# Decay sums by a scan on DVE, and the head norm's halves added on GpSimd, in a gated-linear-attention layer

### Which function is being tuned?

```python
log_a = jax.nn.log_sigmoid(a_code @ w_alpha + b_alpha) / 16      # decay per token and key channel
# for each chunk of tokens, b counted from the chunk's start:
b = jnp.cumsum(ai, axis=2)                                       # cumulative log decay
decay = jnp.exp(jnp.where(causal, b_i - b_j, -jnp.inf))
scores = jnp.einsum('bhijk,bhjk->bhij', q_i * decay, k_j)
o = jnp.einsum('bhij,bhjv->bhiv', scores, v) + jnp.einsum('bhik,bhkv->bhiv', q * jnp.exp(b), state)
state = jnp.exp(b_last) * state + jnp.einsum('bhjk,bhjv->bhkv', k * jnp.exp(b_last - b), v)
...
o = rmsnorm(o, gla_head_norm)                                    # over the 256 value channels of a head
```

### Which lines change?

A1 swaps the operands of the gate product, so that gates come out with key channels on partitions and tokens along the free axis, in four matmuls of 128 columns. The logarithm is written in f32, in place. A2 replaces four matmuls with a triangle of ones by one DVE scan over 512 elements, cut at the four head borders by a mask `segm`; the two exponentials read its result `cum` from SBUF in place of PSUM. B_o gains a GpSimd addition of the two squared halves of each head, and B_norm sums the result with one matmul in place of two.

```diff
         def A1(c):
             zb, zb_b = zb2[c % 2]
-            lp, lp_b = lp2[c % 2]
             bz, bzb = psum()
-            S.mm([(bz[:], aT[:, c * 128:(c + 1) * 128], walpha[:], True, True)], [aT_b[c // 4], wa_b], [bzb])
+            S.mm([(bz[:, h * 128:(h + 1) * 128], walpha[:, h * 128:(h + 1) * 128], aT[:, c * 128:(c + 1) * 128], True, True)
+                  for h in range(4)], [aT_b[c // 4], wa_b], [bzb])
             S.op("act", lambda e: e.activation(out=zb[:], in_=bz[:], func=AF.Exp, scale=-1.0), [bzb], zb_b)
-            S.op("act", lambda e: e.activation(out=lp[:], in_=zb[:], func=AF.Ln, bias=1.0), zb_b, lp_b)
+            S.op("act", lambda e: e.activation(out=zb[:], in_=zb[:], func=AF.Ln, bias=1.0), [], zb_b)
 
         def A2(c):
-            lp, lp_b = lp2[c % 2]
+            zb, zb_b = zb2[c % 2]
...
-            bc, bcb = psum()
-            S.mm([(bc[:, h * 128:(h + 1) * 128], lp[:, h * 128:(h + 1) * 128], triB[:], True, True) for h in range(4)],
-                 lp_b + CB, [bcb])
-            S.op("act", lambda e: e.activation(out=eb[:], in_=v4(bc[:]), func=AF.Exp, scale=-1.0 / 16.0), [bcb], eb_b)
-            S.op("act", lambda e: e.activation(out=enb[:], in_=v4(bc[:]), func=AF.Exp, scale=1.0 / 16.0), [bcb], enb_b)
+            S.op("dve", lambda e: e.tensor_tensor_scan(
+                out=cum[:], data0=segm[:].rearrange("p a b -> p (a b)"), data1=zb[:], initial=0.0,
+                op0=ALU.mult, op1=ALU.add), zb_b + CB, cum_b)
+            S.op("act", lambda e: e.activation(out=eb[:], in_=v4(cum[:]), func=AF.Exp, scale=-1.0 / 16.0), cum_b, eb_b)
+            S.op("act", lambda e: e.activation(out=enb[:], in_=v4(cum[:]), func=AF.Exp, scale=1.0 / 16.0), cum_b, enb_b)
...
@@ B_o
             S.op("act", lambda e: e.activation(out=osq[:], in_=ov_, func=AF.Square), bank_b[0:2], osq_b)
+            oq = osq[:].rearrange("p (h v) i -> p h v i", v=2)
+            S.op("pool", lambda e: e.tensor_tensor(out=osm[:], in0=oq[:, :, 0, :], in1=oq[:, :, 1, :], op=ALU.add),
+                 osq_b, osm_b)
 
         def B_norm(c):
...
-            oq = osq[:].rearrange("p (h v) i -> p h v i", v=2)
-            S.mm([(v4(bn[:]), onesV[:], oq[:, :, vc, :], vc == 0, vc == 1) for vc in range(2)], osq_b + CB, [bnb])
+            S.mm([(v4(bn[:]), onesV[:], osm[:], True, True)], osm_b + CB, [bnb])
```

More of the change, by code:

```diff
@@ L228, in build_program @@
     triB = sb("triB", [128, 128], BF16)
+    segm = sb("segm", [128, 4, 128], BF16)
     onesD = sb("onesD", [128, 128], BF16)
@@ L276, in build_program @@
     aT, aT_b = ov("aT", 73, [128, T], BF16, nb=2)
-    lp2 = [ov(f"lp{i}", 75 + i, [128, 512], BF16) for i in range(2)]
+    cum, cum_b = ov("cum", 75, [128, 512], F32)
     zb2 = [ov(f"zb{i}", 77 + 2 * i, [128, 512], F32) for i in range(2)]
@@ L284, in build_program @@
     rsn, rsn_b = ov("rsn", 97, [128, 4, 128], F32)
+    osm, osm_b = ov("osm", 99, [128, 4, 128], BF16)
     mg, mg_b = ov("mg", 0, [128, 8, T], BF16, nb=16)
@@ L352, in build_program @@
     S.op("dve", lambda e: e.tensor_copy(out=triB[:], in_=small[:, O_TRI:O_TRI + 128]), [const_b], [cb2])
+    S.op("dve", lambda e: e.memset(segm[:], 1.0), [], [cb2])
+    S.op("dve", lambda e: e.memset(segm[:, :, 0:1], 0.0), [], [cb2])
     S.op("dve", lambda e: e.memset(onesD[:], 1.0 / 1024.0), [], [cb2])
```

### Where does the old version spend its time?

One profiled execution on the slowest core, in us unless ns is written; L12 is line 12 of the kernel. 1 busy time (PEld: TensorE's weight loads), 2 busy tenths in 40 slices (PEclk: granted clock), 3 DMA queues, 4 the chain that ended last, 5 costly groups with the idle time before them and its releaser, 6 DMA issues.

```text
span 3179.1 us, 42884 instructions; the slowest of 8 cores (3162.1 to 3179.1 us)
## 1 busy us (share of the span) xinstructions
PE 3086.9 (97%) x15031; PEld 1445.6 (45%) x15334; DVE 1206.4 (38%) x1880; ACT 952.5 (30%) x1637; POOL 506.3 (16%) x573
## 2 busy tenths in 40 slices
PE   5999999999999999999999999999999999999998
PEld 1544454444444454444444445444444444544443
DVE  2222753621421374552242156363242226536212
ACT  2221442521311253351221135243132114525211
POOL 0002111200400220120220112022041021113002
PEclk9999999999999999999999999999999999999999
DMA  7586544253663634334384364244348345422534
GB/s 149 95 158 121 91 80 108 62 96 69 114 130 66 103 67 89 111 68 75 64 160 84 55 107 93 54 120 80 65 82 167 61 77 96 80 67 47 95 70 103
DMA packets 56784, 292.31 MB, mean 92 GB/s; under 512 B 5632, under 2 KB 11136, under 8 KB 32256
## 3 DMA queue, kind: packets, MB, share of 16 engines
q0 software_dynamic: 39024, 251.35, 43.9%
q1 hardware_dynamic: 17552, 38.21, 3.8%
HBM read 495.78 MB, written 22.02 MB: 163 GB/s over the span
## 4 chain that ended last, share of the span: by engine, by line
PE 91%; DVE 3%; DMA 3%; issue 2%; ACT 1%; POOL 0%; SPq 0%; DVEq 0%; ACTq 0%; POOLq 0%
PE psum_all L106 91%; DVE sb_hT L412 2%; DMA sb_slot<-w_in 1%; DMA ov_xin<-x 1%; DMA vo_s<-ov_mst 1%; PE psum_all L122 1%; POOL ov_acc L388 0%; DVE sb_xT L968 0%; SPq L134 0%; DVE ov_pwA L719 0%; DVE sb_xT L523 0%; DVE sb_xT L412 0%; DVE ov_kT L686 0%; DVE ov_pwB L719 0%; ACT L404 0%
## 5 line engine op out<-in xcount | busy, mean ns | idle before, releaser
L106 PE MATMUL psum_all<-sb_hT,sb_slot 128*128 128x512 bf16 x7508 | 1681.1, 380 | 21.8 <-DVE sb_hT L412 9.6
L106 PEld LDWEIGHTS psum_all<-sb_hT,sb_slot 128*128 128x128 bf16 x7680 | 749.5, 98 | 916.3 <-issue 30.3
L106 PE MATMUL psum_all<-ov_gated,sb_slot 128*128 128x512 bf16 x2759 | 609.8, 379 | 4.5 <-DVE sb_hT L412 1.4
L506 DVE TENSOR_TENSOR ov_gated<-psum_all,ov_sl 128x512 bf16<-128x512 f32 x352 | 243.4, 692 | 906.9 <-PE psum_all L106 865.4
L503 ACT ACTIVATE ov_sl<-psum_all 128x512 bf16<-128x512 f32 x352 | 210.1, 597 | 930.8 <-PE psum_all L106 865.5
L106 PEld LDWEIGHTS psum_all<-ov_gated,sb_slot 128*128 128x128 bf16 x2816 | 275.5, 98 | 335.0 <-issue 4.7
L134 POOL DMA_DIRECT2D sb_slot<-ffn_w x176 | 94.8, 540 | 1428.9 <-PE psum_all L106 1358.1
L381 ACT ACTIVATE ov_sqt<-sb_xT 128x512 bf16<-128x512 f32 x224 | 140.1, 629 | 503.4 <-DVE sb_xT L527 197.4
L388 POOL TENSOR_TENSOR ov_acc<-ov_acc,ov_sqt 128x512 f32<-128x512 f32 x196 | 234.3, 1196 | 316.2 <-ACT ov_sqt L381 309.0
L106 PE MATMUL psum_all<-sb_slot,sb_hT 128*128 128x512 bf16 x1001 | 234.3, 379 | 8.6 <-DVE sb_hT L412 4.2
L412 DVE SCALAR_TENSOR_TENSOR sb_hT<-sb_xT,sb_small,ov_rstd 128x512 bf16<-128x512 f32 x192 | 141.4, 794 | 27.9 <-ACT ov_rstd L406 27.9
(11 more groups left out here) (138 smaller groups left out, 2006.4 us busy)
## 6 DMA issues: line engine op xcount, KB each, us to landing
sb_slot<-ffn_w POOLq DMA_DIRECT2D x88, 1024.0 KB, 9.6
sb_slot<-ffn_w POOLq DMA_DIRECT2D x88, 704.0 KB, 6.9
sb_slot<-w_in POOLq DMA_DIRECT2D x40, 1024.0 KB, 14.6
out<-sb_xT SPq DMA_DIRECT2D x14, 1024.0 KB, 15.9
ov_xin<-x SPq DMA_DIRECT2D x12, 1024.0 KB, 13.7
sb_slot<-w_up_a POOLq DMA_DIRECT2D x8, 1024.0 KB, 13.9
sb_slot<-w_mix_out POOLq DMA_DIRECT2D x8, 1024.0 KB, 12.3
sb_slot<-kq_s POOLq DMA_DIRECT2D x8, 1024.0 KB, 5.0
```

Of the source, the lines that this page charges most:

```text
L106: ("ins", (lambda e, o=o, l=l, r=r, st=st, sp=sp: e.matmul(o, l, r, start=st, stop=sp)), i == n - 1)
L506: S.op("dve", lambda e, b3=b3, slt=slt, j=j, s=s: e.tensor_tensor(out=gated[:, j, sl(s)], in0=b3[:], in1=slt[:], op=ALU.mult), [bb3, slb[0 ...
```

### What were the times without the change?

| what | before |
|---|---|
| median of 3 runs | 3432.31 us (3179.95 to 3807.63) |
| profiled execution: time / span of the slowest core | 3180.95 / 3179.1 us |
| spans of the 8 cores | 3162.1 to 3179.1 us |
| TensorE clock granted (share of full speed) | 0.994 to 0.997 |
| PE busy | 3086.9 us, 97% of the span |
| DVE busy | 1206.4 us, 38% |
| ACT busy | 952.5 us, 30% |
| POOL (GpSimd) busy | 506.3 us, 16% |
| chain of work that ended last | PE 91%, DVE 3%, DMA 3% |

### Faster or slower?

Run time went up by 4.3%.

The changed kernel is slower: 3320.65 us median of 9 runs against 3182.2 us for the kernel before, whose runs now number 10. The ratio is 1.0433 (95% interval 1.0421 to 1.0446), or 138 us on 3182.

The account below looks back on a forecast made before the run. TensorE was taken to bound the kernel. A closed loop costing 21 to 25 us a tile, 85 to 100 for four, less some 5 saved, adds about 90 us to the profiled 3180.95: 3270 us, range 3230 to 3305.

Parts of the forecast that it names:

- The main cause: Recurrence: norm matmul waits for the GpSimd addition queued behind Sbf, starts 2.2 us late, and TensorE holds all later work.
- The length of a step: Full recurrence step, five per tile: the loop from norm to next norm takes 12.5 to 13.3 us, 3.0 to 3.7 longer.
- the first wait and the two draining steps cost about 2 us each: Each tile, outside its five full steps: about 2 us for the first wait and for each of two draining steps.
- The savings: TensorE: triangle matmuls 12.4 us, half the norm pairs about 9, less some 3; gain 15 to 20 if nothing else moved.
- The strongest way to the other side: Recurrence: early addition hides the norm's wait behind fill groups, saved matmuls count fully, 3162 us; chance of within 2%: 0.13.

Follow-up runs that it names:

- the addition alone: GpSimd addition and single norm matmul put into the kernel before, gates and triangle matmuls unchanged: ratio 1.0277, 3269 us.
- the scan alone: Full change's gates, DVE scan and exponentials, but the head norm as in the kernel before, two matmuls and no GpSimd addition: ratio 1.0112, 3217 us.

### Why was the prediction wrong in its size?

Forecast: 3270 us, 3230 to 3305, slower. Measured: 3320.65 us, a ratio of 1.0433. The direction and the mechanism held; the forecast loss of 90 us was 138.

**The main cause held.** The norm matmul waits for a GpSimd addition that stands in GpSimd's queue behind Sbf, the bf16 copy of the state, and Sbf waits for a chain of work on DVE (the vector engine) that itself begins with the norm. TensorE stood 84.4 us in 32 such waits, which did not exist before. With Sbf issued behind the addition and all else kept, the ratio fell from 1.0433 to 1.0167, 85 of the 138 us. With the addition alone, without the scan, the kernel was 88 us slower.

**The length of a step held.** Forecast were 12.5 to 13.3 us for a full step of the recurrence, 3.0 to 3.7 more than before, from 8.40 us to the end of the state update, 0.9 to 1.5 for the scan, 2.2 for Sbf and 1.2 for the addition (these add up to 12.7 at the low end, not 12.5). Measured were 13.27 us and 12.92 us for two steps in a row of the first tile. The scan took 1.22 us, the upper end of its estimate, and the addition 1.15. Five full steps together grew by 17.5 us a tile, inside the 15 to 18.5 forecast. In the first of the five the agreement may be luck: DVE is busy with other work there too, and with the scan alone, without any addition, that step was 3 us longer as well.

**The step that failed** was the count around the full steps: "the first wait and the two draining steps cost about 2 us each", with some 5 us of saved TensorE work to take off. Per tile the forecast was 2 us, 15 to 18.5 and 4; measured were 8.5, 17.5 and 7.5, or 134 us in four tiles of one core. Two terms were mis-sized, and the saving did not show.

- Ahead of the first norm a tile lost 8.5 us, not 2. The wait for the addition cost 3.3 us there (with the addition alone). The scan, which the forecast priced only inside the full steps, cost 5.8 us there (with the scan alone). In the first steps DVE also does the pooling of the other mixer branch, and the scan stands behind it and ahead of the eviction of a k bank, the copy that frees a PSUM bank for TensorE. TensorE waited up to 3.50 us at a time for that eviction, 28.7 us in all with the scan alone, against 2.8 us before. With the scan alone the kernel was 36 us slower, although the triangle matmuls were gone: 5.8 us a tile ahead of the first norm and 3 in the step behind it, with the other full steps as short as before (9.5 us). That the pooling is what makes DVE late is read from the trace; no run moved the pooling.
- The two draining steps lost 7.5 us a tile, not 4. After a wait of 3.59 us for the addition the next 16 projection matmuls, which fill the gaps of the recurrence, took 6.17 us in place of 3.62, and in these steps, which have no scan and no q and k products, that fill lies on the path. The forecast kept TensorE's clock as it was. With twelve unused matmuls in each wait the fill took 3.61 us, the draining steps lost 5.2 us in place of 7.5, and the kernel ran at a ratio of 1.038 in place of 1.0433, 17 us less. So 2.3 of the 3.5 us too little are the clock; the rest is that each of the two waits cost 2.6 us in place of 2.

The clock is seen in the changed kernel's stretches of 5 us (each line: stretch, length, busy us and instructions of PE, which is TensorE, PEld, its weight loads, DVE, ACT and POOL, which is GpSimd, then the granted TensorE clock, DMA share and GB/s):

```profile
395.00:400.00 5.00, 1.80 (x10) 0.71 (x8) 2.78 (x6) 1.02 (x1) 2.71 (x2) 0.94 0.01 2
400.00:405.00 5.00, 4.45 (x14) 1.96 (x15) 2.24 (x3) 2.34 (x4) 0.29 (x1) 0.50 0.01 3
405.00:410.00 5.00, 5.00 (x31) 2.60 (x30) 4.10 (x9) 2.23 (x4) 0.71 (x1) 0.88 0.00 0
410.00:415.00 5.00, 3.75 (x33) 2.22 (x31) 1.05 (x2) 2.24 (x4) 3.00 (x2) 1.00 0.00 0
```

And a stretch of the kernel before, from the first gate product to the first norm:

```profile
352.30:373.50 21.20, 21.04 (x132) 11.12 (x134) 15.86 (x28) 12.94 (x22) 2.36 (x5) 1.00 0.27 50
```

In the changed kernel TensorE is busy 1.80 of 5 us, and in the next stretch the granted clock is 0.50, the lower of its two levels (1.2 of 2.4 GHz); it is 1.00 again ten microseconds on. Before, it stood at 1.00 through the recurrence of all four tiles. The Trainium skill, page "TensorE: Matmul & The Clock Gate", section "Loop structure matters more than you think", marks a DVE copy out of PSUM as harmless to the clock as long as the matmuls follow at once. This agrees with the kernel before, where a wait of 0.64 us for such a copy left 8 matmuls at 1.89 us; with the scan alone the matmuls had to wait 3.50 us for one, and the 8 behind it took 3.32 us.

**The savings did not show.** Forecast were 15 to 20 us if nothing else moved: the triangle matmuls (12.4 us) and half of the norm matmuls (9), less 3 for the gate product in four pieces. The gate product gave back under 2 us (13.8 for about 12.1). But with the scan alone, the triangle matmuls gone, a steady step took 9.50 us in place of 9.56: it gained 0.06 us, where 12.4 less 3 us over 32 chunks would be 0.3. A part of this is seen in the trace of the kernel before: the four triangle matmuls of a chunk are listed as 0.39 us, but the next matmuls start 0.22 us behind them, so less than their busy time could be gained. What else took up the rest was not tested.

The strongest way to the other side, an addition hidden behind the fill groups, did not come about even with Sbf issued behind the addition: the squares, the addition and the handovers then ended 1.0 us after the fill, and the step was 10.41 us in place of 9.56.

### What carries over to other kernels?

Before work moves from a full engine to an idle one, look at what stands ahead of it in the idle engine's queue, and what that in turn waits for: GpSimd was 16% busy here, and the addition of 1.15 us closed a loop through four engines. Price a new operation in every phase of a pipeline, the filling and draining steps too, where other work shares the queue and nothing hides a wait. And where a full TensorE is made to wait for some microseconds again and again, count the matmuls behind the wait at the lower clock.

### What did the runs show of the hardware?

- More matmuls made the changed kernel faster: 336 unused ones, twelve in each of 28 waits, took 17 us off. The mean granted clock was 0.990 in place of 0.980.
- A DVE scan of 128x512 f32 took 1.22 us, 1.8 times a plain DVE operation of that size (0.69).
- The GpSimd addition of 128x512 took 1194 ns on average with bf16 operands (median 1149), and 1196 ns with f32 ones in the kernel before (median 1154): the type made no difference. The Trainium skill, page "GPSIMD Engine Reference", section "4.1 Engine selection", puts two-input elementwise work on GpSimd at about twice DVE's time. Beside the 0.69 us of a DVE product of this size it was 1.7 times here.
- Three of the 32 additions took 1.60 to 1.70 us in place of 1.15, each ahead of a tile's first norm. DVE was pooling at the same time, and a pooling operation beside each of them took 1.47 us in place of 0.70.
